# Feed-forward weight pages dealt to the steps in another order, and the first step's loads issued earlier

**Trace summary.** One profiled execution on the slowest core, in us unless ns is written; L12 is line 12 of the kernel. 1 busy time (PEld: TensorE's weight loads), 2 busy tenths in 40 slices (PEclk: granted clock), 3 DMA queues, 4 the chain that ended last, 5 costly groups with the idle time before them and its releaser, 6 DMA issues.

```text
span 457.5 us, 7775 instructions; the slowest of 8 cores (451.1 to 457.5 us)
## 1 busy us (share of the span) xinstructions
PE 425.2 (93%) x3017; PEld 364.9 (80%) x3017; DVE 337.6 (74%) x596; ACT 271.7 (59%) x471; POOL 72.5 (16%) x86
## 2 busy tenths in 40 slices
PE   0799999999999999999999899999997999999993
PEld 0598877798978788887987689997845999999882
DVE  2769876777997467785799985454847998988784
ACT  3698786742764364776334965454263967756563
POOL 7262213050000112020502211050101000000000
PEclk9999999999999999999999999999998999999999
DMA  7932341434141113224431202499799999999401
GB/s 186 320 107 83 101 177 47 109 100 131 55 139 47 47 47 138 92 94 116 138 131 54 94 1 85 131 267 335 278 294 324 357 323 330 334 336 341 179 1 47
DMA packets 19221, 74.51 MB, mean 163 GB/s; under 512 B 6304, under 2 KB 6384, under 8 KB 14448
## 3 DMA queue, kind: packets, MB, share of 16 engines
q1 hardware_dynamic: 19184, 74.01, 49.9%
HBM read 72.94 MB, written 1.06 MB: 162 GB/s over the span
## 4 chain that ended last, share of the span: by engine, by line
PE 70%; DVE 9%; ACT 7%; DMA 7%; issue 5%; POOL 1%; SPq 0%; DVEq 0%; ACTq 0%; POOLq 0%
PE banks L1886 6%; PE banks L1514 6%; PE banks L1887 6%; PE banks L1888 6%; PE banks L1516 6%; PE banks L1515 6%; PE banks L1567 3%; PE banks L1569 3%; PE banks L1568 3%; DMA act_plain<-in_w_down 3%; PE banks L1876 2%; DMA pages<-in_x 2%; PE banks L1715 2%; PE banks L1551 2%; PE banks L1667 2%
## 5 line engine op out<-in xcount | busy, mean ns | idle before, releaser
L1514 PE MATMUL banks<-act_h,ring_h 128*128 128x512 f32 (+1 forms) x200 | 80.5, 403 | 0.4 <-DVE ring_l L450 0.4
L1516 PE MATMUL banks<-act_h,ring_l 128*128 128x512 f32 (+1 forms) x200 | 76.6, 383 | 0.0
L1515 PE MATMUL banks<-act_l,ring_h 128*128 128x512 f32 (+1 forms) x200 | 76.3, 381 | 0.0
L1045 DVE SCALAR_TENSOR_TENSOR area<-area 128x512 f32<-128x512 f32 (+1 forms) x60 | 40.8, 680 | 18.8 <-ACT area L580 17.4
L1514 PEld LDWEIGHTS banks<-act_h,ring_h 128*128 128x128 f32 x200 | 37.6, 188 | 8.8 <-issue 2.7
L1516 PEld LDWEIGHTS banks<-act_h,ring_l 128*128 128x128 f32 x200 | 37.6, 188 | 7.7
L1515 PEld LDWEIGHTS banks<-act_l,ring_h 128*128 128x128 f32 x200 | 37.8, 189 | 5.8
L1567 PE MATMUL banks<-ring_h,act_h 128*128 128x256 f32 x128 | 37.8, 296 | 0.0
L1569 PE MATMUL banks<-ring_h,act_l 128*128 128x256 f32 x128 | 36.2, 283 | 0.0
L450 DVE TENSOR_TENSOR ring_l<-ring_plain,ring_h 128x1024 fp32r<-128x1024 f32 x28 | 34.3, 1231 | 2.5 <-ACT ring_h L568 2.3
L1568 PE MATMUL banks<-ring_l,act_h 128*128 128x256 f32 x128 | 36.1, 282 | 0.0
(11 more groups left out here) (342 smaller groups left out, 1135.7 us busy)
## 6 DMA issues: line engine op xcount, KB each, us to landing
ring_plain<-in_w_channels SPq DMA_DIRECT2D x28, 512.0 KB, 3.5
ring_plain<-in_w_tokens SPq DMA_DIRECT2D x18, 512.0 KB, 4.7
ring_plain<-in_w_down SPq DMA_DIRECT2D x6, 1024.0 KB, 10.4
pages<-in_w_up SPq DMA_DIRECT2D x5, 1024.0 KB, 16.0
act_plain<-in_w_gate SPq DMA_DIRECT2D x5, 1024.0 KB, 15.4
pages<-in_x SPq DMA_DIRECT2D x8, 512.0 KB, 9.2
act_plain<-in_w_out SPq DMA_DIRECT2D x2, 2048.0 KB, 17.4
pages<-in_w_gate SPq DMA_DIRECT2D x3, 1024.0 KB, 13.5
```

The lines of the kernel that those rows point to most:

```text
L1045: ins = e.scalar_tensor_tensor(out=dst, in0=raw[:, n % 2, tap:tap + width], scalar=cw[:, tap, ch:ch + 1], in1=dst, op0=ALU.mult, op1=ALU.add)
L1514: e.matmul(to[:, cols], wh[:, k, :], act_h[:, half, k, cols], start=(k == 0), stop=False, skip_group_check=True)
L1515: e.matmul(to[:, cols], wh[:, k, :], act_l[:, half, k, cols], start=False, stop=False, skip_group_check=True)
L1516: mm = e.matmul(to[:, cols], wl[:, k, :], act_h[:, half, k, cols], start=False, stop=(k == KT - 1), skip_group_check=True)
```

**Timings so far.**

- time, median of 3 runs: 459.59 us (458.05 to 462.84)
- the profiled execution's own time: 459.18 us
- its span, slowest core (core 3): 457.5 us
- spans of cores 0 to 7: 454.2, 452.3, 451.4, 457.5, 451.1, 454.5, 451.7, 455.3 us
- TensorE busy, share of the span: 93%
- VectorE, ScalarE, GpSimd busy: 74%, 59%, 16%
- HBM read over the span: 72.94 MB
- TensorE share of the chain that ended last: 70%

**Computes.**

```python
def hybrid_layer(x, ...):
    h = rms_norm(x, norm1)
    proj = h @ w_in.astype(h.dtype)
    ...
    mix = jnp.concatenate([sb_o.reshape(b, s, SB_WIDTH), dn_o.reshape(b, s, DN_WIDTH),
                           hg_o.reshape(b, s, HG_WIDTH)], axis=-1)
    x = x + mix @ w_out.astype(mix.dtype)
    h2 = rms_norm(x, norm2)
    ff = jax.nn.silu(h2 @ w_gate.astype(h2.dtype)) * (h2 @ w_up.astype(h2.dtype))
    return x + ff @ w_down.astype(ff.dtype)
```

**Patch.** The list of pages is dealt in another order: step 0 takes the two pages of the attention's keys and values and a page of the attention's scratch, step 1 takes ring pages, and the others follow. Every page's load gets a wait of its own for the last use of its buffer (`load_page`). Step 0's three loads are issued behind the ring unit Z0 and ahead of Z1, G and `w_out`, and wait for the attention's last product (`av_done`). Step 4's loads stand ahead of the load of the final gain.

```diff
--- before.py
+++ after.py
@@ -268,7 +268,8 @@
 
         ring_pages = [(flat(ring_plain[:, z, n:n + 2, :]), flat(r[:, n:n + 2, :])) for n in (0, 2) for z, r in ((0, ring_h), (1, ring_l))]
         old_pages = [(act_plain[:, z, 0, n * PAGE:(n + 1) * PAGE], flat(r[:, 0])[:, n * PAGE:(n + 1) * PAGE]) for z, r in ((0, act_h), (1, act_l)) for n in range(2)]
-        PAGES = [(sk_page, sk_page_r), (sv_page, sv_page_r)] + ring_pages + old_pages + [(v_page, v_page_r), (tt_page, tt_page_r)]
+        PAGES = ([(sk_page, sk_page_r), (sv_page, sv_page_r), old_pages[2]] + ring_pages[2:] + ring_pages[:2] + old_pages[:2]
+                 + [old_pages[3], (v_page, v_page_r), (tt_page, tt_page_r)])
         NP = len(PAGES) // 3
         STEP_PAGES = [PAGES[3 * n:3 * n + 3] for n in range(NP)]
         late_pages = [flat(r[:, 1])[:, n * PAGE:(n + 1) * PAGE] for r in (act_h, act_l) for n in range(2)]
@@ -326,28 +327,31 @@
             src = m_dram[th].rearrange("b m j i -> (b m) (j i)").unsqueeze(1).to_broadcast([NB * NM, 2, B * B])
             e.dma_start(s_m[th], src).then_inc(sem("blocks_loaded"), 16)
 
+        def load_page(e, c, q):
+
+            if c == 0 and q == 0:
+                e.wait_ge(sem("av_done"), 2 * SBH)
+            if c == 1 and q == 0:
+                e.wait_ge(sem("dense_done"), INDEX["Z", 1, 1] + 1)
+            if c == 1 and q == 2:
+                e.wait_ge(sem("dense_done"), len(PRODUCTS))
+            if c == 2 and q == 1:
+                e.wait_ge(sem("at_done"), 1)
+                e.wait_ge(sem("ks_done"), NT)
+                e.wait_ge(sem("su_done"), NT - 1)
+            if c == 3 and q == 0:
+                e.wait_ge(sem("o_done"), 1)
+                e.wait_ge(sem("ho_done"), 1)
+            if c >= NP and q == 0:
+                e.wait_ge(sem("up_done"), c - NP + 1)
+            if c >= NP and q == 2:
+                e.wait_ge(sem("down_done"), c - NP + 1)
+            src = (w_gate, w_up, w_down)[q][c]
+            e.dma_start(STEP_PAGES[c % NP][q][0], src).then_inc(sem(f"ff_loaded{c % NP}"), 16)
+
         def load_step(e, c):
-
-            if c < NP:
-                if c == 0:
-                    e.wait_ge(sem("o_sb"), 1)
-                if c == 2:
-                    e.wait_ge(sem("at_done"), 1)
-                    e.wait_ge(sem("ks_done"), NT)
-                    e.wait_ge(sem("su_done"), NT - 1)
-                if c == 3:
-                    e.wait_ge(sem("o_done"), 1)
-                    e.wait_ge(sem("ho_done"), 1)
-            else:
-                e.wait_ge(sem("up_done"), c - NP + 1)
-            (g, _), (u, _), (w, _) = STEP_PAGES[c % NP]
-            e.dma_start(g, w_gate[c]).then_inc(sem(f"ff_loaded{c % NP}"), 16)
-            e.dma_start(u, w_up[c]).then_inc(sem(f"ff_loaded{c % NP}"), 16)
-            if c == 0:
-                e.wait_ge(sem("dense_done"), len(PRODUCTS))
-            if c >= NP:
-                e.wait_ge(sem("down_done"), c - NP + 1)
-            e.dma_start(w, w_down[c]).then_inc(sem(f"ff_loaded{c % NP}"), 16)
+            for q in range(3):
+                load_page(e, c, q)
 
         def gains(e):
             e.wait_ge(sem("norm_xn"), NT)
@@ -388,6 +392,8 @@
                 if th == 0:
                     gains(e)
             while r < len(RING):
+                if r == UNITS["Z", 1, 1][0]:
+                    load_step(e, 0)
                 ring_load(e, r)
                 r += 1
             e.wait_ge(sem("dense_done"), INDEX["HI", 1, 1] + 1)
@@ -397,12 +403,13 @@
             e.wait_ge(sem("v_turned"), 2 * DNH)
             e.dma_start(x_late, x_rows[:, NT - 1, :]).then_inc(sem("x_late_loaded"), 16)
             e.dma_start(gain_2, a["norm2"][0].partition_broadcast(P)).then_inc(sem("gain_loaded"), 16)
-            for c in range(NP):
+            for c in range(1, NP):
                 load_step(e, c)
+            load_step(e, NP)
             e.wait_ge(sem("gates"), 1)
             e.wait_ge(sem("fin_sb"), 1)
             e.dma_start(gain_row, a["final_norm"].partition_broadcast(P)).then_inc(sem("gain_loaded"), 16)
-            for c in range(NP, NF):
+            for c in range(NP + 1, NF):
                 load_step(e, c)
             for n in range(2):
                 e.wait_ge(sem("y"), n + 1)
```

**Forecast.** The prediction took TensorE to bound the stretch from 420 to 436 us, with its standstill on core 3 caused by the weight stream. Its sum was 459.6 - 2.0 + 0.9 = 458.5 us, range 454.8 to 462.5 us.

**Outcome.** The kernel now needs 1.7% more time.

| | before | changed |
|---|---|---|
| time, median of 4 runs each | 460.96 us | 467.61 us (466.56 to 468.99) |
| ratio, 95% interval | 1 | 1.0167 (1.0133 to 1.0200) |
| span of the profiled execution, slowest core | 457.5 us (core 3) | 464.8 us (core 1) |
| range of the cores' spans | 451.1 to 457.5 us | 453.8 to 464.8 us |

What follows compares the result with a forecast made beforehand.

Steps and rivals of the forecast that it cites:

- A new stop of 0 to 2 us: TensorE, on every core, would wait for Z1, wanted at 309.72 us and landing at 309 to 312 us; taken as 0.9 us.
- The rate of the later loads stays as it is: In the weight stream, a page is still released only when the step four ahead is done, so later loads keep their rate.
- Take most of the 2.0 us away on core 3: At 420 to 436 us, two to five microseconds off the stream's backlog would remove most of TensorE's 2.0 us standstill.
- Filling the gap near 320 us: From 320 to 330 us the DMA engines are busy for 0.74; the early loads would fill the 2.6 us idle.
- w_out in time: The load of w_out would land near 329 us, ahead of its use at 334 us.
- The slower way that the forecast named: Z1, G and w_out all late: 3 us at Z1, 2 us at w_out, gain 1, giving 463.5 us; slower by over 1%: 0.13.

**Why the prediction was wrong.**

The forecast was 458.5 us, a little faster, and the time is 467.6 us. **The main cause is that three 1 MB pages, put ahead of the last ring units in the one queue of loads, made the unit Z1 land late, so that TensorE stood still for it on every core and on half of the cores went on at the lower clock; a second cause, not clearly smaller by the times, is the load of the final gain, which the change moved into the middle of the weight stream.** The changed kernel took 1.0167 of the kernel before and, repeated, 1.0154. With the three loads issued behind the ring units, and nothing else altered, it took 462.9 us, 1.0040 of before; with the gain's load alone put back 463.8 us, 1.0056; with both put back 460.5 us, 1.0004.

- *"A new stop of 0 to 2 us" at Z1, taken as 0.9 us.* The mechanism was right and the size was not. TensorE waited 1.7 to 3.3 us on the eight cores of the profiled execution. The forecast put Z1's landing between 309 us at 330 GB/s and 312 us at 284 GB/s; its own figures give 309.8 and 312.3 us, a stop of 0.1 to 2.6 us, and 0.9 us was a choice near the fast end. On core 3, from which it was read, the pages were issued from 294.4 us on, Z1 landed at 312.8 us, and TensorE waited 3.0 us: the slow rate was the right one. On core 1 the pages were issued at 296.5 to 297.6 us and landed at 303.9, 307.5 and 310.9 us, and Z1 behind them at 315.2 us. The Trainium skill, "DMA: Bandwidth & Descriptors", section "Queues, rings and completion order", says that each DMA engine takes its descriptors in the order of its ring; the trace agrees, as the unit issued fourth came in behind the three pages.
- *What follows a stop.* The sum had no term for it. Behind the 3.3 us stop of core 1 the granted clock was 0.50 for 3.6 us and 0.70 for the next 4, and four matmuls of 1.03 us took 1.91. Cores 1, 3, 5 and 7 lost 1.7 to 2.9 us this way. With the stop filled with repeated transposes, this loss was gone on every core and the kernel took 465.0 us beside 466.5 us. The lower clock behind the next stop, 2.6 us ahead of the feed-forward, also came on more cores: on four of eight before, on all eight in three profiles with the stop at Z1 (the changed kernel twice, and with the gain put back), and on four or five of eight in the four other profiles without it. It costs a core 1.0 us (before, 99.3 to 99.5 us of feed-forward with it and 98.3 to 98.5 us without, on cores without further waits). Why the one stop goes with the clock behind the other isn't shown.
- *"The rate of the later loads stays as it is."* This step missed the second cost. The diff also moved the load of the final gain, one row read for all 128 partitions, into the middle of the weight stream, behind step 4's loads. While it ran, full DMA engines moved 220 GB/s, and 335 GB/s in the 8 us after. The feed-forward grew from 99.1 to 101.3 us in the mean of the cores, 1.0 us of it in waits for late weights. With the gain alone put back it took 99.5 us in the one profile, 0.1 us of it in such waits, and the kernel 463.8 us, 1.0056 of before.
- *"Take most of the 2.0 us away on core 3."* The gain did not come. With both costs removed and the early loads kept, the kernel took 460.5 us against 460.4 us, 1.0004 of before. The 2.0 us were one core's wait in one execution, and such waits come at other cores in other executions: 1.6 us on core 7 with both costs removed, and 1.0 and 1.2 us on two cores without early loads at all but with the new order of the pages, where the ratio was 0.9987. Filling the gap near 320 us did not last either: on core 3 the DMA engines, busy for 1.00 of the stretch from 350 to 370 us before, were busy for 0.70 of it after. A later page can be loaded only when the step four ahead of it is done, and the lead became idle time.
- *w_out in time.* This held: no core waits for w_out. The slower way that the forecast named, 463.5 us, had the 3 us at Z1 and a stop for w_out that did not come; it had neither the clock nor the gain. The new order of the pages, to which the sum gave no cost, has none: the ratio with the order alone was 0.9987.

On the cores that ended last in the two profiled executions the sum closes: TensorE ended 7.4 us later, 5.7 us of it between the turn of q (the transposes ahead of Z1's product) and the attention product behind it, 2.1 us because this core came later to the turn of q, and 0.4 us less in the feed-forward, where the core of before had its 2.0 us wait. TensorE's program ahead of the turn of q is the same, and the slowest core came to it as late where step 0's loads stand behind w_out as before (312.2 us with the new order of the pages alone, 311.4 us here), so the 2.1 us are taken as scatter.

One thing stays open. By the ratios each cost alone is 0.40 and 0.56%, together 1.54 to 1.67%; by the medians 2.4 and 3.4 us, together 6.4 to 6.7 us. Whether they add to more than their sum isn't certain. The traces show both on the same late cores: the four that lost clock behind Z1 took 101.2 to 102.9 us in the feed-forward, the other four 99.7 to 101.0 us.

**What to carry to other kernels.**

In a queue that issues in order, a load put ahead pushes every load behind it back by its bytes over the measured rate; work out the landing of the first load that is needed soon at the slowest rate of the trace, and count what TensorE loses at the lower clock after the stop, too. An early load can gain nothing, as here, if the later ones are held by the release of their buffers. Read a diff for what else it reorders: a small load of an odd form in the middle of a full stream can cost as much as the change was to bring (0.4% here).

**What the runs showed of the hardware that was not expected.**

- While a load of 0.5 MB that reads one row for 128 partitions was in the stream, full DMA engines moved less: 220 GB/s at a DMA share of 1.02 on core 7 of the changed kernel, 335 GB/s at 0.98 just after. Before the change the same dip stood where it did no harm; on core 1 the load landed at 360.9 us:

```profile
352.00:356.00 4.00, 4.00 (x36) 4.00 (x35) 3.16 (x5) 3.97 (x4) 0.00 (x0) 1.00 1.03 332
356.00:360.00 4.00, 4.00 (x36) 4.00 (x35) 3.97 (x5) 2.88 (x4) 0.00 (x0) 1.00 0.99 206
360.00:364.00 4.00, 4.00 (x25) 3.51 (x24) 4.00 (x3) 4.00 (x3) 0.00 (x0) 1.00 0.99 361
```

- Whether the clock falls is not told by the length of the stop alone: in the changed kernel's first profile cores 4 and 7 both waited 2.4 us, and core 4 went on at full clock (granted 1.00, 9.0 us to the attention product) while core 7 had 0.60 in the 3.6 us behind the stop and took 10.7 us. With the gain put back a core that waited 2.7 us took 9.0 us, and one that waited 2.0 us took 10.6 us.
